# A hybrid attention and retention layer on eight cores: the next tile's rotated-key projection goes ahead of the retention's inner product

**Trace summary.** The page is one execution under the profiler, slowest core; times in us unless marked ns, Lnnn a source line. Parts: engine busy times, 40 slices in busy tenths (PEclk is TensorE's granted clock), DMA queues, the critical chain, the costliest instruction groups (busy, mean ns, idle before and its releaser), DMA issues.

```text
span 748.3 us, 13815 instructions; the slowest of 8 cores (738.2 to 748.3 us)
## 1 busy us (share of the span) xinstructions
PE 620.6 (83%) x4109; PEld 308.5 (41%) x4180; DVE 551.6 (74%) x1413; ACT 329.3 (44%) x525; POOL 287.4 (38%) x188
## 2 busy tenths in 40 slices
PE   0155764999799999998999889999999999999963
PEld 0022321444344544454445434444444544444431
DVE  1001353778598898899899648987888998899987
ACT  0040214336444664444447435745644654445431
POOL 4001022244254444444456104444444444455442
PEclk9997877999899999999899979999999999999987
DMA  8999996569473333323535676562262223223231
GB/s 167 188 181 175 190 256 156 130 174 147 84 207 78 87 110 92 79 81 97 201 109 142 195 241 185 131 193 78 69 199 79 78 78 78 79 78 99 79 93 56
DMA packets 67225, 97.67 MB, mean 131 GB/s; under 512 B 43808, under 2 KB 49184, under 8 KB 64576
## 3 DMA queue, kind: packets, MB, share of 16 engines
q1 hardware_dynamic: 60352, 81.58, 39.9%
q0 software_dynamic: 6800, 15.21, 13.1%
HBM read 79.99 MB, written 24.38 MB: 139 GB/s over the span
## 4 chain that ended last, share of the span: by engine, by line
PE 51%; DVE 14%; DMA 10%; another core or an unknown queue 10%; issue 7%; ACT 4%; SPq 2%; DVEq 1%; POOLq 0%; ACTq 0%
PE ps L309 26%; PE ps L345 10%; PE ps L326 6%; DMA xt<-wout 3%; DMA mixT<-mixed 2%; PE ps L333 2%; DMA tabt<-tabs 2%; ACT Eb L692 2%; DVE rA L774 2%; DVE sg L789 2%; PE ps L371 2%; DMA srs<-xT_s 1%; DVE Sst L960 1%; DVE rc L811 1%
## 5 line engine op out<-in xcount | busy, mean ns | idle before, releaser
L345 PE MATMUL ps<-wog,mixT 128*128 128x512 bf16 x525 | 127.2, 397 | 17.3 <-DVE gS L976 10.5
L1048 POOL TENSOR_TENSOR qkr<-rA,rB 128x1024 bf16<-128x1024 f32 x33 | 83.2, 2522 | 109.1 <-DVE rB L782 109.1
L1029 POOL TENSOR_TENSOR ot<-ot,lnb_bc 128x1024 f32<-128x1024 f32 x32 | 75.6, 2363 | 95.7 <-ACT ot L666 54.7
L1035 POOL TENSOR_TENSOR scr<-scr,smalls_s 128x1 f32<-128x1 f32 x33 | 45.6, 1383 | 148.9 <-DVE scr L847 146.8
L345 PEld LDWEIGHTS ps<-wog,mixT 128*128 128x128 bf16 x528 | 53.0, 101 | 84.7 <-issue 27.8
L326 PE MATMUL ps<-hT,wsb_q 128*128 128x512 bf16 x242 | 62.5, 406 | 8.9 <-ACT hT L607 7.0
L309 PE MATMUL ps<-wsb_vr,hT 128*128 128x512 bf16 x261 | 64.2, 389 | 5.5 <-DMA wsb_vr<-w_vr 5.1
L309 PE MATMUL ps<-wsb_gr,hT 128*128 128x512 bf16 x261 | 64.1, 390 | 3.9 <-DMA wsb_gr<-w_gr 3.6
L697 ACT ACTIVATE Eb<-ps 128x1024 bf16<-128x1024 f32 x30 | 30.7, 1024 | 76.9 <-PE ps L371 76.9
L309 PE MATMUL ps<-wsb_kr,hT 128*128 128x512 bf16 x250 | 62.9, 394 | 1.9 <-DMA wsb_kr<-w_kr 1.0
L774 DVE TENSOR_TENSOR rA<-ps,tabt 128x1024 f32<-128x1024 f32 x33 | 39.9, 1209 | 31.9 <-PE ps L309 22.8
(11 more groups left out here) (147 smaller groups left out, 1106.5 us busy)
## 6 DMA issues: line engine op xcount, KB each, us to landing
xT_s<-xT SPq DMA_DIRECT2D x8, 2048.0 KB, 9.4
xt<-xp SPq DMA_DIRECT2D x32, 512.0 KB, 4.3
yp<-ot SPq DMA_DIRECT2D x31, 512.0 KB, 3.1
tabt<-tabs SPq DMA_DIRECT2D x33, 128.0 KB, 3.9
wog<-wada POOLq DMA_DIRECT2D x2, 1024.0 KB, 16.7
sld<-wada POOLq DMA_DIRECT2D x2, 1024.0 KB, 43.5
cch<-wada POOLq DMA_DIRECT2D x2, 1024.0 KB, 50.0
sld<-srT SPq DMA_DIRECT2D x8, 256.0 KB, 4.7
```

The lines of the kernel that those rows point to most:

```text
L345: ins = e.matmul(bank(2 + nh), mixT[:, kc, :], wog[:, kc, nh * 512:(nh + 1) * 512], start=kc == 0, stop=kc == 7)
L1029: e.tensor_tensor(o, o, lnb_bc[:], ALU.add).then_inc(p_yout, 1)
L1035: e.tensor_tensor(rsl, vpl, smalls[:, 16:17], ALU.pow).then_inc(p_rsl, 1)
L1048: e.tensor_tensor(qkr[:].rearrange("p h d -> p (h d)"), rA[:], rB[:], ALU.add).then_inc(p_qk, 1)
```

**Old kernel.**

- time, median of 3 (lowest to highest): 745.78 us (745.54 to 750.86)
- time of the profiled execution: 749.86 us
- span of its slowest core, core 2: 748.3 us
- spans of the eight cores: 738.2 to 748.3 us
- mean granted TensorE clock of core 2: 0.950
- TensorE matmul busy: 620.6 us, 83%
- VectorE busy: 551.6 us, 74%
- ScalarE busy: 329.3 us, 44%
- GpSimd busy: 287.4 us, 38%

**Computes.**

```python
h = x * (1.0 + scale) + shift
z = h @ w_in                      # q_a, k_a, v_a, g_a, q_r, k_r, v_r, g_r
# group A: sliding-window attention, 8 query heads of 64, 2 key/value heads, window 128, sinks
# group B: retention, 4 heads of 128, in chunks of 128 tokens:
q_r = rotary(q_r, pos)
k_r = rotary(k_r, pos) * 128 ** -0.5
s = einsum('bihd,bjhd->bhij', q_r, k_r) * dmat
intra = einsum('bhij,bjhe->bihe', s, v_r)
inter = einsum('bihd,bhde->bihe', q_r, S) * q_decay
S_new = gamma ** L * S + einsum('bjhd,bjhe->bhde', k_r * k_decay, v_r)
o_r = groupnorm(intra + inter) * gn_w
mixed = concat([o_a * silu(g_a), o_r * silu(g_r)])
x = layernorm(alpha * x + gate * (mixed @ w_out))
```

**Modification.** In each prompt slot TensorE projects the next unit's rotated keys right after its rotated queries, and waits for `Pr` and runs the inner product after both. The two used to stand on either side of the inner product. The wait of the key projection (ScalarE's copy out of bank 1) moves with it. No other engine's order changes, and no instruction is added or removed.

```diff
@@ -459,6 +459,8 @@
                 scores(u, "c", t_Sc)
                 if nxt:
                     project(u + 1, 0, "qr", None)
+                    e.wait_ge(a_va, at(u))
+                    project(u + 1, 1, "kr", t_zqk)
                 e.wait_ge(v_P, at(u))
                 if n > 0:
                     e.wait_ge(a_Sbf, carried(u - 1))
@@ -467,9 +469,6 @@
                         e.matmul(bank(6, h * 128, (h + 1) * 128), qkrT[:, h, :], Sbf[:, h, :], start=True, stop=False)
                     ins = e.matmul(bank(6, h * 128, (h + 1) * 128), Pr[:, h, :], vr_b[:, h, :], start=n == 0, stop=True)
                 ins.then_inc(t_u, 1)
-                if nxt:
-                    e.wait_ge(a_va, at(u))
-                    project(u + 1, 1, "kr", t_zqk)
                 if n > 0:
                     e.wait_ge(a_Ec, prompts(u))
                     scores(u, "p", t_Sp)
```

**Predicted.** TensorE and VectorE were taken to share the limit: TensorE in slots with two or more chunks, VectorE late in the others. Terms of -7 + 8 us gave +1 us, so 747 us, range 739 to 754 us.

**Effect.** New time over old: 1.0118, so slower.

The change made the kernel slower: 756.43 us (median of 4 runs, 755.70 to 757.19) against 748.32 us for the kernel before (4 runs, 745.54 to 750.97; the table of the kernel before has three of them). The ratio is 1.0118, with a 95% interval of 1.0075 to 1.0161. The spans of the eight cores were 738.2 to 748.3 us before and are 749.6 to 754.9 us after; their medians are 741.6 and 751.2 us.

What follows compares the result with a forecast made beforehand.

Steps and rivals of the forecast that it cites:

- The inner product comes 1.8 us later, VectorE idles about 1.6 us, the transposes stall about 0.7 us: Slots where TensorE does not wait: later inner product delays VectorE's rotation and GpSimd's sum; TensorE stalls some 0.7 us each.
- VectorE is late in slots with none or one chunk; the loss falls on about 12 slots, 8 us: Prompt slots: with none or one chunk TensorE waits for masked scores; about 12 other slots lose 8 us together.
- VectorE's waits for the output projection, 12.0 us in 21 slots, are returned in the 14 slots in which TensorE waits for the masked scores, up to 8 us: Slots where TensorE waits: key projection fills the wait, output projection comes earlier, VectorE waits less; 8 us at most.
- the 7 us of gain: Whole kernel: total gain expected from filled waits for masked scores and from two slots with long waits, 7 us.
- Two long waits with a lowered clock are worth 2 or 3 us: Two slots like that with TensorE's 3.22 us wait, followed by a projection at lowered clock: may return 2 or 3 us.
- The sum: Whole kernel: 7 us of gain against 8 us of loss, -7 + 8, or +1 us.

**Why the prediction was wrong.**

A slot is one pass of the loop, counted from VectorE's masking of the retention's scores (`Pr`) to the next such masking. A chunk is a piece of the attention's query and key projections, which only some slots carry. The 33 slots, numbered from 0, are 32 prompt slots and one decode slot.

**The main cause.** In the 17 slots that grew, TensorE had not waited for the masked scores. There the retention's inner product now ends 1.7 us later within the slot, and VectorE idles 0.95 to 1.40 us before its group statistics. Its rotation comes later too, and with it two things that TensorE needs: VectorE's mask of the attention scores against the previous tile (`Eb`), and GpSimd's sum (`qkr`). In a slot with two chunks both come 1.26 us later. TensorE loses 0.59 us of that before the attention product, waiting for `Eb`, and 0.11 us more before the transposes, waiting for the sum, so the slot grows by 0.70 us. The sum had had 0.56 us of slack. Slots went from 18.98 to 19.69 us, from 17.62 to 18.34 us and from 16.95 to 17.65 us, with two, one and no chunks. On one core that is 12.3 us in 17 slots, while the slots in which TensorE had waited for the masked scores got no shorter at full clock (16.63 us before and after). The kernel went from 748.32 to 756.43 us.

**That this is the cause** was shown by changing how long VectorE and GpSimd take between the inner product and the transposes, with the new order in place. In a slot with two chunks, from the end of the inner product to the end of the sum took 8.10 us and the slot 19.69 us. Lengthened to 9.90 us (by a collision of VectorE with GpSimd), the slot took 21.48 us. Shortened to 7.80 us, by rotating ahead of the statistics, it took 19.38 us. Shortened to 7.32 us, by leaving out the statistics of three heads, it took 18.98 us, the length of before, and stopped there, while VectorE still waited its 22.7 us for the inner product; the kernel took 745.09 us. Leaving out 1.28 us of VectorE's work behind the transposes left such a slot at 19.67 us. With only four of the eight key matmuls in front, 0.87 us of delay stayed within the slack, and the kernel took 746.04 us, ratio 0.9993 (0.9964 to 1.0022). No run separates the mask of `Eb` from the sum: both moved together in all of them, and the split into 0.59 and 0.11 us is read from the timeline.

**Not all of it is that chain.** In a group of four slots, two of the three steps that grew are set by it. The third, from a slot without chunks into the slots that VectorE paces (in which it never had to wait for the inner product), is VectorE's own lost time: in slot 29 its statistics started 1.05 us later, it got back 0.25 us of waiting for the output projection and 0.17 us on a small addition behind the statistics that met less of GpSimd's work, and the slot took 17.64 us and not 16.97. With 1.28 us of row work left out, that step alone went back to what it was before, from 36.61 to 35.61 us for its two slots (35.88 before).

**Point by point.**

- *The inner product comes 1.8 us later, VectorE idles about 1.6 us, the transposes stall about 0.7 us.* Right in size where TensorE had not waited: 1.73, at most 1.40, and 0.70 us. The 0.7 us were partly luck. The forecast moved the sum by 1.6 us, and it moved by 1.26 us. It took the transposes to be ready at 328.2 us in a slot where they had started at 328.05 us, and it left out the 0.25 us between the end of the sum and the transposes. The errors offset each other. It also had the place wrong for the larger part: 0.59 us are lost before the attention product, for `Eb`, which the prediction does not have.
- *VectorE is late in slots with none or one chunk; the loss falls on about 12 slots, 8 us.* Mis-sized. It fell on 17 slots, 12.3 us on one core. TensorE had waited for the masked scores in 14 of the 32 prompt slots, and in all 18 others VectorE now waits for the inner product; one of these is the very first slot, and the other 17 grew. Being late does not go by a slot's own chunks, but by those of the slots ahead of it: slots 24 and 25, with one chunk and none, behind two slots with two, had no wait for the masked scores either. The number 14 gave the count.
- *VectorE's waits for the output projection, 12.0 us in 21 slots, are returned in the 14 slots in which TensorE waits for the masked scores, up to 8 us.* This is the step that failed, and it decides the sum. The two waits are in different slots. In time order on core 2, only 3 of the 21 waits for the output projection (2.8 us of the 12.0) lie in a slot in which TensorE had waited for the masked scores. The other 18 lie in the decode slot and in just the 17 slots that grew, where their return only pays a part of the new idle time. Nor did the output projection come much earlier in the slots with a wait: TensorE now waits 8.4 us in 12 of them for VectorE's update of the carried state, before the value projection, and of 0.75 us of filled wait the output projection got 0.19 us. In a typical such slot VectorE had no idle time to lose: it ran from one mask to the next in 16.63 us, without chunks, before and after. With the new order in 13 of these slots alone the kernel took 746.92 us, ratio 1.0005 (0.9973 to 1.0037), so the 7 us of gain were none.
- *Two long waits with a lowered clock are worth 2 or 3 us.* On core 2 the wait of 3.22 us was followed by a granted clock of 0.50, the lower of the two levels (1.2 GHz of 2.4), for some 6 us, and the slot took 18.85 us. After the change two waits of 1.51 and 1.48 us stood there, the second up to 354.22 us; the clock was 0.74 from 353 to 356 us and 0.69 from 356 to 359 us, and the slot took 17.63 us. But on core 0 a wait of 3.21 us before the change left the clock at 1.00, and that slot took 16.63 us before and after. So this was worth 1.2 us on one core and nothing on another. Windows of core 2, then of core 0, both before (the last three columns: granted clock, DMA share, GB/s):

```profile
353.00:356.00 3.00, 2.18 (x11) 1.43 (x13) 3.00 (x9) 0.00 (x0) 0.72 (x1) 0.50 0.79 240
356.00:359.00 3.00, 3.00 (x9) 0.78 (x8) 2.72 (x14) 0.34 (x1) 2.64 (x2) 0.50 1.00 410
```

```profile
345.00:352.00 7.00, 6.26 (x35) 2.94 (x36) 6.72 (x22) 2.95 (x6) 3.38 (x2) 1.00 0.87 319
```

- *The sum.* The forecast of -7 + 8 = +1 us became about 0 + 12.3 us in the prompt slots of core 0, and 10.2 us from its first slot to its last, with a decode slot that was 2.1 us shorter there. Between the medians of the kernel lie 8.1 us.

**What to carry to other kernels.**

Two waits whose totals fit together in a table may lie in different slots; put both on the same time axis before one is said to pay for the other. Filling the wait of an engine that does not set the pace of that slot returned nothing here; look for the wait again a little later on the same engine, for the next result of the one that does. When work is moved ahead of something that another engine needs, follow the whole loop through the other engines back to the mover, by every result that it takes from them, take off the slack of each (here 0.56 us for the sum), and count every slot that does not already wait. If a move has to be tried, move it only in the slots that wait, or move only as much as the slack holds.

**What the runs showed of the hardware.**

A tiny instruction on VectorE can take as long as a large one on GpSimd. The addition of 128x4 numbers, both inputs in SBUF, took 0.16 us alone, 0.50 us where GpSimd's addition of 2.35 us had 0.48 us left, and 2.06 us where that had 2.04 us left, each time until GpSimd's had ended. The Trainium skill, "SBUF — State Buffer", section "SBUF: two separate sides", says that VectorE (with two SBUF inputs, against a GpSimd instruction that reads SBUF) and GpSimd take a shared pair of ports exclusively for a whole instruction, and that the other one blocks fully; the trace agrees. With VectorE's row centring moved into its idle time this collision lengthened slot 27 by 1.8 us, in a kernel that took 827.01 us; with the statistics of three heads left out it took back their gain in the slots that VectorE paces.

The table of waits is not complete: after the change it still puts only 2 waits of the transposes down to GpSimd's sum (4.6 us), as before (3.1 us). In the timeline TensorE's weight loads for them follow a gap of 0.42 us that is labelled "issue":

```profile
644.84 0.46 PEld L333 LDWEIGHTS ps<-identb_s,qkr 128*128 128x128 bf16 x8 [0.42 <-issue]
```

What gave the wait away is the constant distance of 0.25 us between the end of the sum and the transposes. The gap is not what it cost: the matmuls of the chunk were still running in it, and the transposes' own start moved by some 0.11 us against the attention product.
